# The RMS factor moved out of `h` and into the evictions, transposes inside the preceding product, other loads at the head

## The chip, the cores and the metric

The kernel runs on one core of a Trainium2 chip. The metric is device time in microseconds of one execution, the median of several runs. Engines are named as in the profile: PE is TensorE (PEld its weight loads), DVE is VectorE, ACT is ScalarE, POOL is GpSimd, SP is SyncE, which issues most DMAs.

## The reference

A trunk of two layers over 256 tokens of width 1024. Each layer is `x = x + mixer(rmsnorm(x))`, then `x = x + ffn(rmsnorm(x))`; a last `rmsnorm` ends it.

```python
def rmsnorm(x, g):
    y = xf * lax.rsqrt(jnp.mean(xf * xf, axis=-1, keepdims=True) + RMS_EPS)
    return (y * g).astype(x.dtype)
...
z = h @ w_in            # conformer value and gate, short conv B, C, x, two branch gates
a = a_val * sigmoid(a_gate);  a = causal_dwconv(a, conv_a) + bias;  a = silu(layernorm(a));  y_a = a @ w_a
u = causal_dwconv(s_c * s_x, conv_b);  y_b = (s_b * u) @ w_b
y = (sigmoid(g_a) * y_a + sigmoid(g_b) * y_b) @ w_o
```

The first layer's `ffn` is a dense SwiGLU, `(silu(h @ w1) * (h @ w3)) @ w2` with 2816 hidden columns; the second one's is a mixture of 8 experts with the top 2 of `h @ router` for each token and 3584 hidden columns each.

## The kernel before

The 256 tokens are two tiles of 128 (`t` is 0 or 1). Weights are streamed in units of 128x2048 floats (1 MB) through six `raw` buffers. Each unit is split: ScalarE copies it to a rounded high part (`hi`, L463), VectorE subtracts to get the low part (`lo`, L736; for some units POOL does this, L425), each into one of three buffers. TensorE makes three products of 128x512 for each pair of operands, high by high, high by low, low by high (L1166 to L1168), so a unit is 24 products for both tiles.

The order of work of every engine is written out by hand, and each engine works through its list in order. Semaphores join the lists: `unit_hi`, `unit_lo`, `unit_done` for units, `h_ready` for the normalised tile, `tT_done`, `tT_hi`, `tT_lo` for its transposes.

A norm (`norm` on ScalarE and on VectorE, `norm_block`) is this chain for each tile: `residual` adds the product to `x` (L768); ScalarE squares the tile and sums it (L471); VectorE makes the inverse root in nine small dependent steps (L744 to L755) and then `h = x * rstd * gain` (L757); TensorE transposes `h` in eight pieces (`transposes`, L1218); ScalarE and VectorE split the transposed tile in two halves each (L478, L774); then products start. There are five norms: norm 0 at the head, norm 1 ahead of the dense block, norm 2 ahead of layer 1's mixer, norm 3 ahead of routing and experts, and the final one. `up_by_tile` makes the first two units of a block, tile 0 first; the transposes of tile 1 stand after tile 0's first unit. The mixer ends with `w_o` in pieces of one unit and one tile (`down_tile`), the last of them tile 1 with the fourth unit; the dense block ends in the same way.

In the mixer the long convolution is made of taps: half of the channels on VectorE (L822), half with ScalarE multiplying (L514) and POOL adding (L445). They start with the transposed product of the first two column groups. In routing, VectorE makes `chosen` (the top 2 flags) from the router's product of each tile; the experts' tokens are then gathered by products of a selection matrix with `h` (`gather`, L1421).

At the head SP issues `x` tile 0, unit 0, the gain of norm 0 as a broadcast to 128 partitions, `x` tile 1, and then the units.

## Time and profile before

| | us |
|---|---|
| median of 3 runs | 1575.13 (1574.19 to 1575.35) |
| the profiled execution | 1575.36, its span 1573.5 |
| PE busy | 1507.4 (96%) |
| DVE busy | 1249.4 (79%) |
| ACT busy | 1005.3 (64%) |
| POOL busy | 182.8 (12%) |

Busy time is an average over stages; a matmul's duration in the profile contains the pipeline, so the distance from one start to the next is its pace. Times in the rows count from the span's start. A bracket at a row's end says how long the engine was idle before it and what ended the wait.

### The profile page before, as it was taken

Reading aid. Unit: us, or ns where it says so; the run is one execution under the profiler, and the core shown is the slowest. Engines: PE = TensorE matmul, PEld = TensorE weight load, DVE = VectorE, ACT = ScalarE, POOL = GpSimd, SP = SyncE. Lnnn points to the kernel's source line nnn. Section 1 sums busy time; section 2 is a strip of 40 time slices with the busy share of each in tenths; the row PEclk is TensorE's granted clock in tenths of the full one; section 3 lists DMA queues with packets and bytes.
Section 4 is the critical chain, followed back from the end, with each engine's and each line's share of the span. In section 5 each row is a group of like instructions: output and inputs, shape, how many; then the busy total and the mean of one; then the engine's idle time right before and its main releaser. Section 6 shows DMA issues by size and latency. Waiting matters only on the chain.

```text
span 1573.5 us, 19878 instructions
## 1 busy us (share of the span) xinstructions
PE 1507.4 (96%) x6922; PEld 1242.4 (79%) x6922; DVE 1249.4 (79%) x1020; ACT 1005.3 (64%) x832; POOL 182.8 (12%) x166
## 2 busy tenths in 40 slices
PE   7997899999997899999999999999999999999996
PEld 5886688887886678888888887887888888888884
DVE  5887654447787678888889889888889888888886
ACT  4774343334774457767767776777767776776774
POOL 2792100001594000000000000000000000000000
PEclk9998999999998989999999999999999999999999
DMA  9544455545653459999999999999998999999992
GB/s 352 187 161 133 161 200 187 187 161 178 206 180 118 145 180 370 374 319 361 374 328 353 380 347 335 377 350 331 376 371 315 366 376 323 366 373 319 373 365 100
DMA packets 189416, 446.91 MB, mean 284 GB/s; under 512 B 7136, under 2 KB 9232, under 8 KB 189376
## 3 DMA queue, kind: packets, MB, share of 16 engines
q1 hardware_dynamic: 188448, 444.10, 79.3%
q0 software_dynamic: 928, 2.28, 0.4%
q8 instruction: 25, 0.41, 0.1%
q14 instruction: 15, 0.12, 0.0%
HBM read 445.30 MB, written 1.05 MB: 284 GB/s over the span
## 4 chain that ended last, share of the span: by engine, by line
PE 75%; DVE 10%; issue 9%; ACT 4%; POOL 1%; DVEq 0%; DMA 0%; SPq 0%; ACTq 0%; POOLq 0%
PE ps L1166 24%; PE ps L1168 23%; PE ps L1167 23%; DVE w_lo L736 3%; ACT w_hi L463 2%; PE ps L1421 2%; PE ps L1341 2%; POOL conv_a L445 1%; DVE x L1073 1%; DVE h L757 1%; DVE ps L822 1%; DVE ln_sum L886 1%; PE ps L1218 1%; DVE newton L751 1%; ACT h L471 1%
## 5 line engine op out<-in xcount | busy, mean ns | idle before, releaser
L736 DVE TENSOR_TENSOR w_lo<-raw,w_hi 128x2048 fp32r<-128x2048 f32 x413 | 948.2, 2306 | 233.6 <-ACT w_hi L463 232.0
L463 ACT ACTIVATE w_hi<-raw 128x2048 fp32r<-128x2048 f32 x421 | 805.7, 1916 | 256.0 <-PE ps L1168 254.4
L1166 PE MATMUL ps<-w_hi,actT_hi 128*128 128x512 f32 (+1 forms) x1440 | 567.0, 394 | 12.7 <-DVE w_lo L736 7.8
L1168 PE MATMUL ps<-w_hi,actT_lo 128*128 128x512 f32 (+1 forms) x1440 | 559.7, 389 | 0.0
L1167 PE MATMUL ps<-w_lo,actT_hi 128*128 128x512 f32 (+1 forms) x1440 | 559.0, 388 | 0.0
L1166 PEld LDWEIGHTS ps<-w_hi,actT_hi 128*128 128x128 f32 x1440 | 271.5, 189 | 74.3 <-DVE w_lo L736 14.1
L1168 PEld LDWEIGHTS ps<-w_hi,actT_lo 128*128 128x128 f32 x1440 | 271.4, 188 | 56.2
L1167 PEld LDWEIGHTS ps<-w_lo,actT_hi 128*128 128x128 f32 x1440 | 271.6, 189 | 52.8
L1166 PE MATMUL ps<-w_hi,branch_hi 128*128 128x512 f32 x600 | 238.7, 398 | 15.0 <-issue 9.0
L1167 PE MATMUL ps<-w_lo,branch_hi 128*128 128x512 f32 x600 | 235.7, 393 | 0.0
L1168 PE MATMUL ps<-w_hi,branch_lo 128*128 128x512 f32 x600 | 235.6, 393 | 0.0
L1166 PEld LDWEIGHTS ps<-w_hi,branch_hi 128*128 128x128 f32 x600 | 113.8, 190 | 43.7 <-issue 15.0
L1168 PEld LDWEIGHTS ps<-w_hi,branch_lo 128*128 128x128 f32 x600 | 113.7, 189 | 24.6
L1167 PEld LDWEIGHTS ps<-w_lo,branch_hi 128*128 128x128 f32 x600 | 114.0, 190 | 21.8
L445 POOL TENSOR_TENSOR conv_a<-conv_a,h 128x256 f32<-128x256 f32 x120 | 124.9, 1083 | 0.0
L616 ACT ACTIVATE branch_hi<-ps 128x512 fp32r<-128x512 f32 (+1 forms) x68 | 39.7, 593 | 79.7 <-PE ps L1341 79.7
L610 ACT ACTIVATE gates<-ps 128x512 f32<-128x512 f32 (+1 forms) x68 | 39.7, 593 | 72.9 <-PE ps L1168 72.9
L425 POOL TENSOR_TENSOR w_lo<-raw,w_hi 128x2048 fp32r<-128x2048 f32 x8 | 38.3, 4786 | 246.1 <-ACT w_hi L463 245.7
L514 ACT ACTIVATE h<-convin_a,params 128x256 f32<-128x256 f32 x124 | 53.5, 501 | 15.9 <-POOL conv_a L445 15.9
L956 DVE TENSOR_TENSOR branch_lo<-ps,branch_hi 128x512 fp32r<-128x512 f32 (+1 forms) x68 | 45.5, 677 | 20.1 <-ACT branch_hi L616 20.1
L949 DVE TENSOR_TENSOR a_tok<-ps,gates 128x512 f32<-128x512 f32 (+1 forms) x68 | 45.5, 676 | 3.5 <-PE ps L1168 3.5
L822 DVE SCALAR_TENSOR_TENSOR ps<-convin_a,params,ps 128x256 f32<-128x256 f32 x116 | 47.3, 478 | 0.0
(149 smaller groups left out, 544.6 us busy)
## 6 DMA issues: line engine op xcount, KB each, us to landing
raw<-in_l_moe_w SPq DMA_DIRECT2D x336, 1024.0 KB, 7.1
raw<-in_l_w_in SPq DMA_DIRECT2D x36, 1024.0 KB, 5.2
raw<-in_l_ffn_w SPq DMA_DIRECT2D x33, 1024.0 KB, 5.1
raw<-in_l_w_o SPq DMA_DIRECT2D x8, 1024.0 KB, 4.9
raw<-in_l_w_b SPq DMA_DIRECT2D x4, 1024.0 KB, 4.9
raw<-in_l_w_a SPq DMA_DIRECT2D x4, 1024.0 KB, 4.9
gain<-in_l_norm POOLq DMA_DIRECT2D x3, 512.0 KB, 5.1
x<-in_x SPq DMA_DIRECT2D x2, 512.0 KB, 5.8
```

The source lines that it names most:

```text
L445: eng.tensor_tensor(acc, acc, tap(n), ALU.add).then_inc(tap_added, 1)
L463: nc.scalar.activation(w_hi[u.split][:, :], raw[u.raw][:, :], ACT.Copy).then_inc(unit_hi, 1)
L514: nc.scalar.activation(tap(n), convin_a[:, c, k:k + SEQ], ACT.Copy, scale=params[l][:, k * NC + c:k * NC + c + 1]).then_inc(tap_ready, 1)
L610: nc.scalar.activation(silu[:, t, 0:width], ps[:, 4 + t, 0:width], ACT.Silu).then_inc(silu_ready, 1)
L616: nc.scalar.activation(gT_hi[:, 0:k, P * t:P * t + P], ps[:, 4 + t, 0:width].rearrange("p (k n) -> p k n", k=k), ACT.Copy).then_inc(gT_hi_ ...
L736: nc.vector.tensor_tensor(w_lo[u.split][:, :], raw[u.raw][:, :], w_hi[u.split][:, :], ALU.subtract).then_inc(unit_lo, 1)
L822: ins_ = nc.vector.scalar_tensor_tensor(out=acc if k < KA - 1 else conv_a[:, c, :], in0=src, scalar=w, in1=acc, op0=ALU.mult, op1=ALU.add)
L949: nc.vector.tensor_tensor(g_tok[:, t, 0:width], ps[:, 6 + t, 0:width], silu[:, t, 0:width], ALU.mult).then_inc(g_ready, 1)
L956: nc.vector.tensor_tensor(gT_lo[:, 0:k, P * t:P * t + P], ps[:, 4 + t, 0:width].rearrange("p (k n) -> p k n", k=k), gT_hi[:, 0:k, P * t:P ...
L1166: mm(dst, act_hi, wh, start=start, stop=False)
L1167: mm(dst, act_hi, wl, start=False, stop=False)
L1168: return mm(dst, act_lo, wh, start=False, stop=stop)
```

## The change

`h` becomes `x * gain` (`gained`); the inverse root `rstd` is made beside it (`root`, with a semaphore `rstd_ready`) and multiplied in where products leave PSUM: as `scale` of ScalarE's activations in the mixer and the dense block, as the scalar of VectorE's products there, in the router's logits, and by a scaling of `h` on ScalarE ahead of the gather. The final norm stays as it was (`final_norm`). Transposes of tile 0 move into the middle of the last piece of the mixer and of the dense block; those of tile 1 into the middle of tile 0's second unit. POOL gives the low part of the block's second unit to VectorE, which makes it in two halves. At the head the gain is loaded as one row ahead of `x`, spread by two products with a row of ones into PSUM, and unit 0 is loaded and split in halves; `first_products` is TensorE's order there. ScalarE squares into `gates` instead of `h`.

```diff
 @@ loads at the head (SP)
+            eng.dma_start(gain[0:1, :], norms[0].rearrange("(a d) -> a d", a=1)).then_inc(first_gain_landed, 16)
             eng.dma_start(x[:, 0, :], x_rows[:, 0, :]).then_inc(x_landed[0], 16)
             for n, src in enumerate(static_units):
-                load(Unit(n), src)
                 if n == 0:
-                    load_gain(eng, 0)
+                    for half in range(2):
+                        eng.dma_start(raw[0][:, UNIT // 2 * half:UNIT // 2 * (half + 1)].rearrange("p (k n) -> p k n", k=2),
+                                      src[:, 2 * half:2 * half + 2, :]).then_inc(raw_landed[0] if half else half_landed, 16)
                     eng.dma_start(x[:, 1, :], x_rows[:, 1, :]).then_inc(x_landed[1], 16)
+                else:
+                    load(Unit(n), src)
 @@ POOL
-                if l:
-                    lo(Unit(LAYER_UNITS + 1))
...
-                if l == 0:
-                    lo(Unit(MIX_UNITS + 1))
 @@ ScalarE
-                    last = nc.scalar.activation(dst(t), ps[:, Z_BANKS[k] + t, :], func)
+                    if k == A_GATE:
+                        eng.wait_ge(rstd_ready, 2 * 2 * l + t + 1)
+                    last = nc.scalar.activation(dst(t), ps[:, Z_BANKS[k] + t, :], func,
+                                                scale=rstd[:, 4 * l + t:4 * l + t + 1])
...
+            for half in range(2):
+                part = slice(UNIT // 2 * half, UNIT // 2 * (half + 1))
+                if half:
+                    transposed_hi(0, 0)
+                eng.wait_ge(raw_landed[0] if half else half_landed, 16)
+                nc.scalar.activation(w_hi[0][:, part], raw[0][:, part], ACT.Copy).then_inc(unit_hi if half else half_hi, 1)
+            transposed_hi(0, 1)
+            hi(Unit(1))
             norm(0, 0)
-            hi(Unit(0))
-            transposed_hi(0, 0)
             norm(0, 1)
-            hi(Unit(1))
-            transposed_hi(0, 1)
             hi(Unit(2))
...
+            for t in range(TT):
+                eng.wait_ge(rstd_ready, 2 * 3 + t + 1)
+                nc.scalar.activation(h[:, t, :], h[:, t, :], ACT.Copy, scale=rstd[:, 6 + t:6 + t + 1]).then_inc(h_scaled, 1)
 @@ VectorE
+                if k:
+                    eng.wait_ge(gain_landed, 16 * k)
+                    nc.vector.tensor_tensor(h[:, t, :], x[:, t, :], gain[:, :], ALU.mult).then_inc(h_ready, 1)
+                else:
+                    eng.wait_ge(gain_spread, 1)
+                    eng.wait_ge(x_landed[t], 16)
+                    nc.vector.tensor_tensor(h[:, t, :], x[:, t, :], ps[:, 2:4, :].rearrange("p b n -> p (b n)"),
+                                            ALU.mult).then_inc(h_ready, 1)
...
             def norm_block(k, r, m):
+                u = Unit(m + 1)
                 residual(k - 1, 0, m)
-                norm(k, 0)
+                eng.wait_ge(x_ready, 4 * (k - 1) + 2)
+                gained(k, 0)
+                root(k, 0)
+                if k < 3:
+                    eng.wait_ge(raw_landed[u.raw], u.loads * 16)
+                    eng.wait_ge(unit_hi, u.n + 1)
+                    half_lo_of(u, 0)
+                transposed_lo(r, 0)
                 residual(k - 1, 1, m)
-                transposed_lo(r, 0)
-                norm(k, 1)
-                if k == 3:
+                eng.wait_ge(x_ready, 4 * (k - 1) + 4)
+                gained(k, 1)
+                if k < 3:
+                    half_lo_of(u, 1)
                     transposed_lo(r, 1)
-                else:
-                    transposed_lo(r, 1)
-                    eng.wait_ge(unit_lo, m + 2)
+                    root(k, 1)
                     lo(Unit(m + 2))
...
+                chosen_of(0)
+                transposed_lo(5, 1)
+                root(3, 1)
+                chosen_of(1)
...
+            gained(0, 0)
+            eng.wait_ge(half_landed, 16)
+            eng.wait_ge(half_hi, 1)
+            half_lo_of(Unit(0), 0)
             transposed_lo(0, 0)
-            norm(0, 1)
+            gained(0, 1)
+            eng.wait_ge(raw_landed[0], 16)
+            eng.wait_ge(unit_hi, 1)
+            half_lo_of(Unit(0), 1)
+            transposed_lo(0, 1)
             lo(Unit(1))
-            transposed_lo(0, 1)
+            root(0, 0)
+            root(0, 1)
             lo(Unit(2))
 @@ TensorE
             def up_by_tile(n, r, bank):
+                u0, u1 = Unit(n), Unit(n + 1)
+                eng.wait_ge(unit_lo, u0.n + 1)
+                eng.wait_ge(tT_lo, 4 * r + 1)
+                tile_products(u0, 0, 0, bank, range(4))
+                eng.wait_ge(tT_lo, 4 * r + 2)
+                eng.wait_ge(half_lo, {2: 2, 3: 3}[r])
+                tile_products(u1, 1, 0, bank, range(2))
+                transposes(r, 1, h_ready, norm_of(r) * TT + 2)
+                eng.wait_ge(unit_lo, u1.n + 1)
+                tile_products(u1, 1, 0, bank, range(2, 4))
+                for j, u in enumerate((u0, u1)):
+                    eng.wait_ge(tT_lo, 4 * r + 2 + j + 1)
+                    tile_products(u, j, 1, bank, range(4)).then_inc(unit_done, 1)
+
+            def first_products():
+                eng.wait_ge(first_gain_landed, 16)
+                for b in range(2):
+                    last = mm(ps[:, 2 + b, :], ones[0:1, :], gain[0:1, BANK * b:BANK * (b + 1)], start=True, stop=True)
+                last.then_inc(gain_spread, 1)
+                eng.wait_ge(pool_step, 2)
+                transposes(0, 0, h_ready, 1)
+                eng.wait_ge(half_lo, 1)
+                eng.wait_ge(tT_lo, 1)
+                tile_products(Unit(0), 0, 0, 0, range(2))
+                transposes(0, 1, h_ready, 2)
+                eng.wait_ge(unit_lo, 1)
+                tile_products(Unit(0), 0, 0, 0, range(2, 4))
+                eng.wait_ge(tT_lo, 3)
+                tile_products(Unit(0), 0, 1, 0, range(4)).then_inc(unit_done, 1)
+                eng.wait_ge(tT_lo, 4)
+                eng.wait_ge(consts_ready, 3)
+                up_unit(Unit(1), 1, 0, TT)
...
-                    last = down_tile(U + U_WO + j, act, 2 * j, t, 0, j == 0, j == 3)
+                    last = down_tile(U + U_WO + j, act, 2 * j, t, 0, j == 0, j == 3,
+                                     (lambda: transposes(3 * l + 2, 0, h_ready, (2 * l + 1) * TT + 1)) if (t, j) == (1, 3) else None)
...
+                    if isinstance(i, int) and i == 0:
+                        eng.wait_ge(h_scaled, TT)
```

## Rows read from the trace of the kernel before

**Rows 1.** Stretches: busy us of PE, PEld, DVE, ACT, POOL; granted clock; DMA share, GB/s.

```profile
150.00:200.00 50.00, 44.13 (x199) 35.15 (x198) 33.08 (x44) 21.27 (x23) 5.93 (x2) 0.97 0.47 158
190.00:192.00 2.00, 2.00 (x6) 1.54 (x5) 0.90 (x2) 1.23 (x1) 0.00 (x0) 0.50 0.41 156
1000.00:1100.00 100.00, 99.52 (x464) 82.15 (x463) 88.00 (x56) 71.21 (x50) 0.00 (x0) 1.00 0.97 351
```

**Rows 2.** TensorE's waits: total us, times, longest.

```profile
PE ps L1218 <- DVE h L757: 17.2, 7, 10.2
```

**Rows 3.** Timeline of the head: start and duration in us, instruction, idle time before it.

```profile
0.71 0.39 SPq L338 DMA_DIRECT2D x<-in_x  x1
...
4.19 1.06 ACT L471 ACTIVATE h<-x 128x1024 f32<-128x1024 f32 x1 [2.21 <-DMA x<-in_x]
...
8.75 1.28 DVE L757 SCALAR_TENSOR_TENSOR h<-x,rstd,gain 128x1024 f32<-128x1024 f32 x1 [1.50 <-DMA gain<-in_l_norm]
...
12.90 0.80 PE L1166 MATMUL ps<-w_hi,actT_hi 128*128 128x512 f32 x1 [0.77 <-DVE actT_lo L774]
```

**Rows 4.** Timeline of TensorE at norm 2.

```profile
375.20 0.50 PE L1166 MATMUL ps<-w_hi,actT_hi 128*128 128x512 f32 x1 [0.98 <-DVE actT_lo L774]
...
388.66 0.39 PE L1166 MATMUL ps<-w_hi,actT_hi 128*128 128x512 f32 x1
...
389.34 0.39 PE L1166 MATMUL ps<-w_hi,actT_hi 128*128 128x512 f32 x1
```

**Rows 5.** Timeline of TensorE at the head.

```profile
17.76 0.58 PE L1168 MATMUL ps<-w_hi,actT_lo 128*128 128x512 f32 x1
...
27.63 0.39 PE L1166 MATMUL ps<-w_hi,actT_hi 128*128 128x512 f32 x1
```

**Rows 6.** DMA issues: count, KB each, median us to landing.

```profile
out<-h SPq DMA_DIRECT2D x2, 512.0 KB, 2.6
```

**Rows 7.** Timeline of norm 3 and routing.

```profile
536.07 1.28 DVE L768 TENSOR_TENSOR x<-x,ps 128x512 f32<-128x512 f32 x2 [0.44 <-PE ps L1168]
...
547.92 1.97 PE L1218 MATMUL ps<-ident,h 128*128 128x128 f32 x8 [2.02 <-DVE h L757]
...
555.76 0.17 DVE L998 TENSOR_SCALAR chosen<-rank 128x8 f32<-128x8 f32 x1
...
558.56 6.55 PE L1421 MATMUL ps<-sel,h 128*128 128x128 f32 x32 [1.56 <-DVE sel L1049]
```

**Rows 8.** Groups by line: count, busy us, mean ns of one, idle before.

```profile
L736 DVE TENSOR_TENSOR w_lo<-raw,w_hi 128x2048 fp32r<-128x2048 f32 x413 | 948.2, 2306 | 233.6 <-ACT w_hi L463 232.0
...
L1073 DVE SCALAR_TENSOR_TENSOR x<-ps,cur_weight,x 128x512 f32<-128x512 f32 x32 | 22.4, 746 | 5.2 <-PE ps L1460 5.2
L774 DVE TENSOR_TENSOR actT_lo<-ps,actT_hi 128x512 fp32r<-128x512 f32 x24 | 15.6, 686 | 5.5 <-ACT actT_hi L478 5.5
```

**Rows 9.** Timeline of norm 1.

```profile
174.83 1.28 DVE L768 TENSOR_TENSOR x<-x,ps 128x512 f32<-128x512 f32 x2 [0.43 <-PE ps L1168]
...
177.33 0.15 DVE L744 TENSOR_SCALAR sumsq<-sumsq 128x1 f32<-128x1 f32 x1 [1.22 <-ACT h L471]
...
177.61 1.92 ACT L463 ACTIVATE w_hi<-raw 128x2048 fp32r<-128x2048 f32 x1 [0.31 <-PE ps L1168]
...
179.25 1.28 DVE L757 SCALAR_TENSOR_TENSOR h<-x,rstd,gain 128x1024 f32<-128x1024 f32 x1
...
182.66 0.50 PE L1166 MATMUL ps<-w_hi,actT_hi 128*128 128x512 f32 x1 [0.98 <-DVE actT_lo L774]
...
187.66 1.09 PE L1218 MATMUL ps<-ident,h 128*128 128x128 f32 x8 [1.94 <-DVE h L757]
...
188.50 0.51 PE L1166 MATMUL ps<-w_hi,actT_hi 128*128 128x512 f32 x1
...
198.39 0.39 PE L1166 MATMUL ps<-w_hi,actT_hi 128*128 128x512 f32 x1
```

More of the change, by code:

```diff
@@ L470, in norm @@
                     eng.wait_ge(x_ready, 4 * (k - 1) + 2 * t + 2)
-                nc.scalar.activation(h[:, t, :], x[:, t, :], ACT.Square, scale=float(D) ** -0.5,
+                squares = h[:, t, :] if k == 4 else gates[:, t, 0:D]
+                nc.scalar.activation(squares, x[:, t, :], ACT.Square, scale=float(D) ** -0.5,
                                      accum_out=sumsq[:, 2 * k + t:2 * k + t + 1]).then_inc(sumsq_ready, 1)
@@ L609, in chunk_silu @@
                 for t in range(nt):
-                    nc.scalar.activation(silu[:, t, 0:width], ps[:, 4 + t, 0:width], ACT.Silu).then_inc(silu_ready, 1)
+                    if nt == TT and isinstance(g, int) and g == 0:
+                        eng.wait_ge(rstd_ready, 2 + t + 1)
+                    nc.scalar.activation(silu[:, t, 0:width], ps[:, 4 + t, 0:width], ACT.Silu,
+                                         scale=rstd[:, 2 + t:2 + t + 1] if nt == TT else 1.0).then_inc(silu_ready, 1)
             def gT_high(g, nt, width):
@@ L737, in lo, with root @@
                                         ALU.subtract).then_inc(unit_lo, 1)
-            def norm(k, t):
+            def root(k, t):
                 s = 2 * k + t
@@ L754, in norm, with gained, half_lo_of, final_norm @@
                 done(nc.vector.tensor_scalar(w, w, -1.0, 1.5, ALU.mult, ALU.add))
-                done(nc.vector.tensor_tensor(y, y, w, ALU.mult))
-                eng.wait_ge(*((gain_landed, 16 * k) if k else (first_gain_landed, 16)))
-                nc.vector.scalar_tensor_tensor(out=h[:, t, :], in0=x[:, t, :], scalar=rstd[:, s:s + 1],
+                nc.vector.tensor_tensor(y, y, w, ALU.mult).then_inc(rstd_ready, 1)
+            def gained(k, t):
+                if k:
[6 more added lines that the diff above has]
+                                            ALU.mult).then_inc(h_ready, 1)
+            def half_lo_of(u, half):
+                part = slice(UNIT // 2 * half, UNIT // 2 * (half + 1))
+                nc.vector.tensor_tensor(w_lo[u.split][:, part], raw[u.raw][:, part], w_hi[u.split][:, part],
+                                        ALU.subtract).then_inc(unit_lo if half else half_lo, 1)
+            def final_norm(t):
+                root(4, t)
+                eng.wait_ge(rstd_ready, 2 * 4 + t + 1)
+                eng.wait_ge(gain_landed, 16 * 4)
+                nc.vector.scalar_tensor_tensor(out=h[:, t, :], in0=x[:, t, :], scalar=rstd[:, 8 + t:8 + t + 1],
                                                in1=gain[:, :], op0=ALU.mult, op1=ALU.mult).then_inc(h_ready, 1)
@@ L1177, in _, with tile_products @@
             gT = (gT_hi, gT_lo)
-            def up_by_tile(n, r, bank):
-                transposes(r, 0, h_ready, norm_of(r) * TT + 1)
-                for t in range(TT):
-                    for j in range(2):
-                        u = Unit(n + j)
-                        eng.wait_ge(tT_lo, 4 * r + 2 * t + j + 1)
-                        eng.wait_ge(unit_lo, u.n + 1)
-                        for q in range(4):
-                            last = product(ps[:, bank + t, :], stationary(act, 4 * j + q, t),
-                                           weights(u, BANK * q, BANK * (q + 1)),
-                                           start=(j == 0 and q == 0), stop=(j == 1 and q == 3))
-                        if t == TT - 1:
-                            last.then_inc(unit_done, 1)
-                        elif j == 0:
-                            transposes(r, 1, h_ready, norm_of(r) * TT + 2)
+            def tile_products(u, j, t, bank, qs):
+                for q in qs:
+                    last = product(ps[:, bank + t, :], stationary(act, 4 * j + q, t),
+                                   weights(u, BANK * q, BANK * (q + 1)),
+                                   start=(j == 0 and q == 0), stop=(j == 1 and q == 3))
+                return last
@@ L1321, in mixer, with down_tile @@
                         last.then_inc(res_tile0_done, 1)
-            def down_tile(n, left, k0, t, bank, first, final):
+            def down_tile(n, left, k0, t, bank, first, final, halfway=None):
                 u = Unit(n)
@@ L1327, in down_tile @@
                 for q in range(2):
+                    if q and halfway is not None:
+                        halfway()
                     for b in range(2):
```

55 lines of the change are left out of this document (36 added, 19 removed).

## The prediction

> **What bounds the kernel now.** I read the stretches first [rows 1]. In the expert part TensorE is busy for 99.5 of 100 us while the DMA share is 0.97: nothing is added to that part, so it costs what it costs and only shifts in time. Idle TensorE lies elsewhere: from 150 to 200 it is busy for 44.13 of 50 us, and that is where norm 1 stands. The waits of TensorE [rows 2] name the cause: 17.2 us in 7 waits end with VectorE's L757, the instruction that writes the normalised `h`. So the question is how long TensorE stands still at the head, at norm 1 (dense block), norm 2 (mixer of layer 1) and norm 3 (routing), before and after.
>
> The part between these places (two mixers, the dense chunks) follows the time at which its first products start: the tap chains on POOL and VectorE begin with the transposes that TensorE makes from its first two column groups. A gain at the head or at a norm is therefore not lost in the mixer; it moves everything behind it.
>
> **The head.** Before, `x` tile 0 is asked for at 0.71 and ScalarE starts on it at 4.19, so 512 KB land 3.48 us after the issue. `h` of tile 0 starts at 8.75, because it waits for the broadcast gain, not for the root; the first product starts at 12.90 [rows 3]. The twelfth product starts at 17.76, so the first ones are 0.43 to 0.44 apart, which is the 1.2 GHz level; at the 2.4 GHz level they are 0.227 apart (388.66 to 389.34 for three [rows 4]), so that the 24 of a unit take 5.45. The third unit (gate columns) starts at 27.63 [rows 5].
>
> After, a gain row of 4 KB goes first and TensorE spreads it with two fp32 products. No row has so small a load on SP's queue. Bounds: it can't land before its issue at 0.71 plus nothing, and not later than the 3.48 us that 512 KB took on the empty queue; the nearest row is the store of 512 KB with 2.6 us [rows 6], which I take: 3.3. The spread itself has its price from the gather, which is also fp32: 32 instructions of 128 columns in 6.55 us at 1.2 GHz [rows 7], 0.205 each; a product of 512 columns is two instructions of four times that, so both take 3.3 us. It ends at 6.6 to 6.7. VectorE then multiplies `x` by the spread gain out of PSUM. The residue L774, also out of PSUM, takes 0.686 for 128x512 [rows 8], so 1.37 for twice that: 8.1. Four transposes at the slow level (0.97, half of the eight at 547.92 [rows 7]), ScalarE's copy of 512 columns (0.6, an estimate from the 1.06 for 1024 [rows 3]) and VectorE's residue (0.69) bring the first product to 10.4, 2.5 us earlier. Six products at 0.43 end at 12.95. VectorE meanwhile makes the second residue, `h` of tile 1 (ready 12.65) and the second half of unit 0 (1.15 us, half of L736's 2.3 us [rows 8], ready 13.8), so the transposes of tile 1 follow without a wait, to 14.9. Six more products end at 17.5, twelve at the fast level at 20.2. Unit 1 is split by ScalarE (15.55 to 17.45) and VectorE (to 19.75): in time. Its 24 products end at 25.65. Unit 2 is what comes late now: the two squares on ScalarE (1.25 each with the read of the sum) and the two roots on VectorE (1.9 each, from the first small step at 177.33 to L757 at 179.25 [rows 9]) stand in front of it, and its low part is ready at 25.8. Against 27.63 that is **1.8 us** saved. Bounds: if the gain row takes the full 3.48 us, 0.9; if TensorE is at its fast level from the first transposes on, unit 2 is ready at 23.75 and the saving is 3.85.
>
> The Trainium skill, DMA: Bandwidth & Descriptors, section Anatomy of one DMA, puts the fixed cost of a transfer at about 2 us; by that the row lands at 2.7 and the head saves 2.4 (an estimate from that page). No run here shows a load that small alone.
>
> **Norm 1 (dense block).** Before [rows 9]: residual of tile 0 at 174.83, first root step 177.33, `h` at 179.25, so the transposes come only after the mixer's last product; first products at 182.66; the same wait for tile 1, whose transposes start at 187.66, 1.94 us after TensorE had nothing else. POOL (L425) makes the low part of the second unit beside it. The third unit of the block starts at 198.39.
>
> After, `h` is `x` times gain with no root in it: residual to 176.1, one product of 128x1024, priced as L757 with its 1.28, to 177.4. The last mixer piece (tile 1, fourth unit) starts its products at 177.35, and its middle is at 178.7, so the transposes inside it (0.84 us, as from 187.66 to 188.50) find `h` ready with 1.3 us to spare; the piece then ends at 180.95. VectorE makes the root (to 179.35), then waits for ScalarE's copy of the second unit (177.61 plus 1.92) and makes the half that POOL had (179.6 to 180.75), then the residues (181.4, 182.05), residual of tile 1 (183.3), its `h` (184.65), second half (185.8). TensorE starts the block at 181.45, has twelve products by 184.2, six by 185.55, transposes tile 1 to 186.4, goes on with six to 187.75, then 24 without a wait: 193.2 instead of 198.39, **5.2 us**. Of this 1.7 is the slow stretch before: after the wait of 1.94 us for `h` and its transposes the granted clock was 0.50 [rows 1], and the 36 products from 188.50 to 198.39 took 9.9 us instead of 8.2; such a wait is gone, so I count it. If the level falls all the same, 3.5 remain. What is late next is the third unit's low part, behind the second root: 192.15, still in time.
>
> **Norm 2** starts its block at 375.20, 192.54 us after norm 1's 182.66, and has no slow stretch: the third unit starts at 389.34 [rows 4]; after, 193.2 plus those 192.54 us is 385.75. **3.6 us**.
>
> **Norm 3 (routing).** Residual of tile 0 at 536.07; the second `chosen` ends at 555.93; the gather starts at 558.56 [rows 7]. After, by the same steps: first transposes inside the last piece, which ends at 542.2; residues 542.7, residual of tile 1 544.0, its `h` 545.2. Then the first `chosen` (eight small steps of about 0.21, like those of the root) to 547.0, residue of tile 1 to 548.3, second root to 550.2. The 16 router products of tile 1 start at 547.75 and take 1.8 us at the fast level and 3.3 at the slow one (0.205 each), so the second `chosen` ends between 552.0 and 553.0. Before, the transposes of tile 1 took 1.97 us for eight, which is the slow level, so the slow end is nearer: **3.2 us** (bounds 2.9 to 3.9). ScalarE's two scalings of `h` (1.06 each, as the square) end at 551.3, before the gather (about 555.4) and before the exponential is asked for.
>
> **Edits that I cost at nothing.** Evictions with a scale: on VectorE the form with a scalar takes 0.746 (L1073) where the plain one takes 0.686 (L774) for 128x512 out of PSUM [rows 8]; 0.06 us in each of some 20 instructions, 1.2 us in all, covered by products that run 5.45 us per unit meanwhile; without cover it would be those 1.2 us. ScalarE's scale from a register column costs it nothing that a row shows. The squares go to `gates` instead of `h`, the gain loads on POOL's queue wait for `h` as before and land long before the next norm. At the end, the final norm has one wait more behind its own last step, under 0.1 us.
>
> **Sum.** 1.8 + 5.2 + 3.6 + 3.2 = 13.8 us. The profiled execution took 1575.36 (span 1573.5 and 1.86 around it); 1561.6 after. The median of the runs is 0.23 lower, so **1561.4**.
>
> **Rivals.**
> (a) VectorE becomes the limit at the norms: it now does in order what POOL did beside it, and each half subtraction stands before the residues that TensorE waits for. My own chain has TensorE already 0.5 us behind it. If each semaphore step costs more than I took, 2 us return at norms 1 and 2 and 1 at routing: 1566.4. For it: the number of dependent steps; against: a half costs only 1.15 [rows 8], and the two residues that TensorE waits for were in VectorE's queue before as well.
> (b) The head gives nothing: the gain row lands late or the spread is slower, and unit 2 is late by as much: 1563.2. For it: a 3.3 us spread at the slow level now stands ahead of all; against: `h` waited until 8.75 before.
> (c) The fast level comes early: the spread gives TensorE work from 3.3 us on, so the products may find it at 2.4 GHz; head 3.85, routing 3.9, sum 16.6: 1558.6. For it: in the head before, the pace rose while products ran [rows 3, 5]; against: there are pauses of 1.4 and 0.5 us in between. The Trainium skill, TensorE: Matmul & The Clock Gate, Part 1, says that activity releases the half rate that is the default; by that this rival would hold, and the head here is where it is seen.
> (d) The change doesn't do what it says: the pause at a norm is set by residual and transposes of tile 1, and the wait for `h` only gets another name: within 3 us of before. Against: 1.9 us of root steps lie before each `h`.
> (e) Slower: TensorE takes its queue in order, and in the middle of the last piece it now waits for `h`. If that comes late, six products, the residual of tile 1 and all behind them come late. The reserve is 1.3 us; the saving is eaten when `h` is 5.9 us late at each of three norms (1.3 plus 13.8 over 3); 1 us more gives about 1578. Against: the gain tile is loaded long before, and the residual ends at 176.1.
>
> **How the numbers follow.** As forecast, 1559.5 to 1563: 0.48. (a) 0.14, (b) 0.15, (c) 0.15, (d) 0.04, (e) 0.04. About 0.2% (3.1 us) is what a measurement of this kernel can tell from no change. Faster: all but (d) and (e), 0.92; same 0.04; slower 0.04. The range takes in (a) to (c) with their bounds: 1556.5 to 1567; forecast alone 1559.5 to 1563.
>
> **What would show it.** The third unit at 25.8 in the head; eight transposes inside the mixer's last piece; TensorE's wait at the start of the dense block on a residue (L774's successor) and under 1 us; the pace 0.23 through norm 1; gather about 14 us before 558.56. Wrong it would be if TensorE waited in the middle of the last piece, if half subtractions ended its waits for over 1 us, or if the expert part were longer than before.

## The result and the profile after

| | before | after |
|---|---|---|
| median, us | 1574.79 (1574.19 to 1575.35, 4 runs) | 1560.22 (1560.05 to 1561.25, 4 runs) |
| ratio, 95% interval | | 0.9909 (0.9892 to 0.9926) |
| profiled execution, its span | 1575.36, 1573.5 | 1560.05, 1558.3 |

It is 14.6 us faster by the medians and 15.3 by the two profiled executions, of which the one before lay at the upper end of its runs and the one after at the lower end of its own; the forecast was 13.8, to 1561.4. In the changed kernel's lines the products are L1239 to L1241, `h` is L782 (head: L786), the residue of transposes L817, the residual L811, low parts L756 and (halves) L792.

TensorE's waits after (total us, times, longest), which answer to [rows 2]:

```profile
PE ps L1282 <- DMA gain<-in_l_norm: 2.3, 1, 2.3
PE ps L1531 <- DVE sel L1115: 1.9, 1, 1.9
PE ps L1239 <- DVE actT_lo L817: 1.6, 3, 0.7
...
PE ps L1319 <- DVE h L786: 1.4, 1, 1.4
PE ps L1508 <- DVE actT_lo L817: 1.2, 1, 1.2
PE ps L1319 <- DVE h L782: 1.0, 1, 1.0
```

The 17.2 us in 7 waits for `h` have become 2.4 us in 2, one at the head and one at the routing. Most of the old sum is one wait of 10.2 us, TensorE's start at the head; there TensorE now waits 2.3 us for the gain row, spreads it for 3.75 and waits 1.4 for `h`, so that little of the 10.2 is time gained. Of the 7.0 us at norms 1 to 3, 1.0 is left; the waits for residues are small too (1.6 and 1.2). The stretches that answer to [rows 1]:

```profile
150.00:200.00 50.00, 47.02 (x217) 38.35 (x217) 35.37 (x47) 23.73 (x22) 0.60 (x1) 1.00 0.58 191
...
1000.00:1100.00 100.00, 99.52 (x464) 82.03 (x463) 87.95 (x58) 70.92 (x49) 0.00 (x0) 1.00 0.97 348
```

At norm 1 TensorE is busy 2.9 us longer out of 50 and the clock is granted whole (1.00); the expert part is as it was, 99.52 of 100 us. The head, TensorE's timeline with the first `h` of VectorE, against [rows 3, 5]:

```profile
2.28 3.75 PE L1282 MATMUL ps<-gain,ones 1*128 1x512 f32 x4 [2.28 <-DMA gain<-in_l_norm]
7.43 1.94 PE L1319 MATMUL ps<-ident,h 128*128 128x128 f32 x8 [1.40 <-DVE h L786]
10.02 0.76 PE L1239 MATMUL ps<-w_hi,actT_hi 128*128 128x512 f32 x1 [0.65 <-DVE actT_lo L817]
...
14.85 0.57 PE L1240 MATMUL ps<-w_lo,actT_hi 128*128 128x512 f32 x1
...
19.61 0.47 PE L1239 MATMUL ps<-w_hi,actT_hi 128*128 128x512 f32 x1 [0.54 <-DVE w_lo L756]
...
25.31 0.50 PE L1239 MATMUL ps<-w_hi,actT_hi 128*128 128x512 f32 x1
```

```profile
6.06 1.22 DVE L786 TENSOR_TENSOR h<-x,ps 128x1024 f32<-128x1024 f32 x1 [5.95 <-PE ps L1282]
...
22.96 4.49 DVE L756 TENSOR_TENSOR w_lo<-raw,w_hi 128x2048 fp32r<-128x2048 f32 x2
```

The third unit starts at 25.31, as its low part is made (22.96 plus 2.29, so 25.25); at its pace of 0.23 TensorE would have come to it at 25.17. Norm 1, VectorE and then TensorE, and TensorE at norm 2, against [rows 9, 4]:

```profile
172.35 1.28 DVE L811 TENSOR_TENSOR x<-x,ps 128x512 f32<-128x512 f32 x2 [0.40 <-PE ps L1241]
173.67 1.23 DVE L782 TENSOR_TENSOR h<-x,gain 128x1024 f32<-128x1024 f32 x1
...
177.15 1.22 DVE L792 TENSOR_TENSOR w_lo<-raw,w_hi 128x1024 fp32r<-128x1024 f32 x1 [0.41 <-ACT w_hi L468]
178.29 1.28 DVE L817 TENSOR_TENSOR actT_lo<-ps,actT_hi 128x512 fp32r<-128x512 f32 x2
```

```profile
176.24 1.03 PE L1319 MATMUL ps<-ident,h 128*128 128x128 f32 x8
...
179.12 0.47 PE L1239 MATMUL ps<-w_hi,actT_hi 128*128 128x512 f32 x1 [0.47 <-DVE actT_lo L817]
...
183.33 1.03 PE L1319 MATMUL ps<-ident,h 128*128 128x128 f32 x8
...
191.02 0.39 PE L1239 MATMUL ps<-w_hi,actT_hi 128*128 128x512 f32 x1
...
378.67 0.39 PE L1239 MATMUL ps<-w_hi,actT_hi 128*128 128x512 f32 x1
```

Tile 0's transposes stand in the mixer's last piece without a bracket: `h` was done at 174.90, 1.3 us before them. The block starts behind a wait of 0.47 for a residue. Routing, against [rows 7]:

```profile
524.29 1.28 DVE L811 TENSOR_TENSOR x<-x,ps 128x512 f32<-128x512 f32 x2 [0.44 <-PE ps L1241]
...
541.22 0.17 DVE L1059 TENSOR_SCALAR chosen<-rank 128x8 f32<-128x8 f32 x1
```

```profile
533.30 1.29 PE L1319 MATMUL ps<-ident,h 128*128 128x128 f32 x8 [1.01 <-DVE h L782]
535.78 0.38 PE L1508 MATMUL ps<-router_parts,actT_hi 128*128 128x16 f32 x1 [1.20 <-DVE actT_lo L817]
...
544.34 5.42 PE L1531 MATMUL ps<-sel,h 128*128 128x128 f32 x32 [1.87 <-DVE sel L1115]
551.17 0.50 PE L1239 MATMUL ps<-w_hi,actT_hi 128*128 128x512 f32 x1 [1.41 <-DVE actT_lo L1121]
```

From one landmark to the next, before less after, the saving is spread as follows. The residual of norm 2 was at 367.38 before and is at 360.00; the first expert product was at 566.53.

| stretch | how measured | saved | forecast |
|---|---|---|---|
| head | third unit 27.63 to 25.31 | 2.3 | 1.8 |
| mixer 0 | residual 174.83 to 172.35, less the head's | 0.2 | 0 |
| norm 1 | third unit 198.39 to 191.02, less 2.5 | 4.9 | 5.2 |
| norm 2 | third unit 389.34 to 378.67, less 7.4 | 3.3 | 3.6 |
| mixer 1 | residual 536.07 to 524.29, less 10.7 | 1.1 | 0 |
| routing | gather 558.56 to 544.34, less 11.8 | 2.4 | 3.2 |
| gather | first expert product 566.53 to 551.17, less 14.2 | 1.1 | 0 |
| experts | profiled executions 15.3, less 15.4 | -0.1 | 0 |

### The profile page after: what moved, and what is told of

Read it like the earlier page. It is cut to its first block, busy times and chain, and to the rows that moved or that the text cites. A ratio compares the mean times of both kernels' runs of the same rounds, so it can differ in the third digit from the quotient of the medians.

```text
span 1558.3 us, 19900 instructions
## 1 busy us (share of the span) xinstructions
PE 1505.0 (97%) x6926; PEld 1239.3 (80%) x6926; DVE 1252.2 (80%) x1025; ACT 1010.8 (65%) x835; POOL 172.1 (11%) x164
## 3 DMA queue, kind: packets, MB, share of 16 engines
q0 software_dynamic: 928, 2.28, 0.5%
## 4 chain that ended last, share of the span: by engine, by line
PE 79%; DVE 9%; issue 7%; ACT 4%; POOL 1%; DVEq 0%; DMA 0%; ACTq 0%
PE ps L1239 25%; PE ps L1241 24%; PE ps L1240 24%; DVE w_lo L756 3%; ACT w_hi L468 3%; PE ps L1531 2%; PE ps L1448 2%; DVE x L1139 1%; DVE ps L873 1%; POOL conv_a L452 1%; DVE ln_sum L938 1%; PE ps L1319 0%; DVE gates L985 0%; DVE a_tok L1007 0%; DVEq L1106 0%
## 5 line engine op out<-in xcount | busy, mean ns | idle before, releaser
L756 DVE TENSOR_TENSOR w_lo<-raw,w_hi 128x2048 fp32r<-128x2048 f32 x412 | 946.0, 2306 | 222.6 <-ACT w_hi L468 220.2
L1239 PE MATMUL ps<-w_hi,actT_hi 128*128 128x512 f32 (+1 forms) x1440 | 566.6, 393 | 11.9 <-DVE w_lo L756 8.2
L1241 PE MATMUL ps<-w_hi,actT_lo 128*128 128x512 f32 (+1 forms) x1440 | 558.6, 388 | 0.0
L1239 PEld LDWEIGHTS ps<-w_hi,actT_hi 128*128 128x128 f32 x1440 | 270.9, 188 | 74.0 <-DVE w_lo L756 14.5
L1241 PEld LDWEIGHTS ps<-w_hi,actT_lo 128*128 128x128 f32 x1440 | 270.8, 188 | 56.1
L1239 PE MATMUL ps<-w_hi,branch_hi 128*128 128x512 f32 x600 | 238.3, 397 | 15.6 <-issue 9.5
L1241 PE MATMUL ps<-w_hi,branch_lo 128*128 128x512 f32 x600 | 235.0, 392 | 0.0
L1239 PEld LDWEIGHTS ps<-w_hi,branch_hi 128*128 128x128 f32 x600 | 113.5, 189 | 43.9 <-issue 15.2
L1241 PEld LDWEIGHTS ps<-w_hi,branch_lo 128*128 128x128 f32 x600 | 113.4, 189 | 24.6
L622 ACT ACTIVATE gates<-ps 128x512 f32<-128x512 f32 x56 | 33.6, 600 | 49.1 <-PE ps L1241 49.1
L523 ACT ACTIVATE h<-convin_a,params 128x256 f32<-128x256 f32 x124 | 53.5, 502 | 15.3 <-POOL conv_a L452 15.3
L1448 PEld LDWEIGHTS ps<-ident,a_tok 128*128 128x128 f32 x268 | 33.0, 140 | 7.9
L1448 PE MATMUL ps<-ident,a_tok 128*128 128x128 f32 x268 | 39.3, 272 | 0.0
```

The lines of the kernel that those rows point to most:

```text
L523: nc.scalar.activation(tap(n), convin_a[:, c, k:k + SEQ], ACT.Copy, scale=params[l][:, k * NC + c:k * NC + c + 1]).then_inc(tap_ready, 1)
L622: nc.scalar.activation(silu[:, t, 0:width], ps[:, 4 + t, 0:width], ACT.Silu, scale=rstd[:, 2 + t:2 + t + 1] if nt == TT else 1.0).then_inc ...
L756: nc.vector.tensor_tensor(w_lo[u.split][:, :], raw[u.raw][:, :], w_hi[u.split][:, :], ALU.subtract).then_inc(unit_lo, 1)
L1239: mm(dst, act_hi, wh, start=start, stop=False)
L1241: return mm(dst, act_lo, wh, start=False, stop=stop)
L1448: last = nc.tensor.transpose(ps[:, 4 + t, P * k:P * k + P], g_tok[:, t, P * k:P * k + P], ident[:, :])
```

## The experiments

Each stands against the changed kernel; ratios are to the kernel before, measured beside it. The theory is that of the prediction: `h` without the root, and transposes ahead of the block's start, take TensorE's waits at the norms; the head gains by its loads.

**The root back in `h` at norms 1 to 3**, evictions with a factor of one, transposes where the change put them.

```diff
-  tensor_tensor(h, x, gain, mult)
+  root(k, t); wait(rstd_ready); scalar_tensor_tensor(h, x, rstd, gain, mult, mult)
```

> The changed kernel with one part undone: at norms 1, 2 and 3 the inverse root is again made ahead of h and multiplied into it, and the evictions behind these norms multiply by a column of ones instead, so that their number and form stay the same. My theory: the root's 1.9 us stand again ahead of h, TensorE waits for tile 0's h in the middle of the last piece for about 1.8 us and again for tile 1's h; worked out from the changed kernel's rows this is 3.3 us at each of norms 1 and 2 and about 3.5 at routing, 10 us in all: 1570. Rival: the transposes inside the piece and the halves on VectorE carry the saving, and taking the root out of the chain is worth under 3 us: below 1563.5.

Measured: 1573.58 (1572.78 to 1574.75, 11 runs), ratio 0.9994 (0.9985 to 1.0003): 13.4 us dearer than the changed kernel, not distinguishable from before. TensorE at norm 1 and at the routing:

```profile
178.27 1.09 PE L1319 MATMUL ps<-ident,h 128*128 128x128 f32 x8 [1.78 <-DVE h L784]
186.62 1.09 PE L1319 MATMUL ps<-ident,h 128*128 128x128 f32 x8 [1.77 <-DVE h L784]
...
538.81 1.09 PE L1319 MATMUL ps<-ident,h 128*128 128x128 f32 x8 [1.78 <-DVE h L784]
547.15 1.97 PE L1319 MATMUL ps<-ident,h 128*128 128x128 f32 x8 [4.18 <-DVE h L784]
```

The transposes inside the last piece now wait for `h`, and the piece waits with them. That is the mechanism of rival (e), seen with its price: norm 1 costs 3.6 us more (residual to residual 191.23 against 187.65), norm 2 with mixer 1 5.0 (169.30 against 164.29), the routing to the second `chosen` 5.2 (22.13 against 16.93, where the kernel before had 19.69). So early transposes with a late `h` are worse than before at the routing: removing the root from `h` is what makes the new place of the transposes possible. Of the 3.4 us that I had not expected, 1.4 is a slow stretch in mixer 1 (granted clock 0.71 from 498 to 503).

**Tile 0's transposes behind the piece**, where they were before; `h` stays without the root.

```diff
-  down_tile(..., halfway=lambda: transposes(r, 0, ...))
+  down_tile(...);  ...;  transposes(r, 0, ...)      # at the block's start
```

> The changed kernel with one part undone: tile 0's transposes stand behind the last piece of the mixer and of the dense block again, not in its middle. My theory: this part is worth little, because VectorE is busy with the half subtraction until shortly before the residue could start anyway: about 0.45 us at each of norms 1 and 2 and 1.2 at routing, 2.1 in all: 1562.3. Rival: the transposes, ScalarE's copy and the residue stand open at every norm, some 2.2 us each: 1566.8.

Measured: 1563.52 (1563.14 to 1564.30, 5 runs), ratio 0.9930 (0.9916 to 0.9943), 3.3 us dearer. The wait for the residue at norm 1's block grew to 1.07:

```profile
177.55 1.03 PE L1320 MATMUL ps<-ident,h 128*128 128x128 f32 x8
179.66 0.47 PE L1239 MATMUL ps<-w_hi,actT_hi 128*128 128x512 f32 x1 [1.07 <-DVE actT_lo L817]
```

Norm 1 costs 0.7, norm 2 with mixer 1 1.5 (about 1.1 of it more products at the slow level, whose number differs between executions of the same code too), the routing 1.3. So the place of the transposes is the smaller part.

**POOL makes the second unit's low part again** at norms 1 and 2, VectorE is relieved of it. It tests rival (a).

```diff
-  half_lo_of(u, 0) ... half_lo_of(u, 1)     # VectorE
+  lo(u)                                     # POOL
```

> The changed kernel with one part undone: POOL makes the low part of the second unit at norms 1 and 2 again, in one piece, and VectorE has none of it. My theory: POOL needs 4.8 to 5.3 us from ScalarE's copy on and is ready about when TensorE comes to the second unit, while VectorE's residue comes 1 us earlier; the two cancel, and VectorE's product of x and gain (two inputs in SBUF) ends with POOL's instruction: within 1 us of the changed kernel, 1559.5 to 1561.5. Rival: moving this work off POOL is what freed the norms, worth 2 us or more at each: 1564 or more.

Measured: 1560.65 (1559.79 to 1562.15, 5 runs), ratio 0.9912 (0.9899 to 0.9926): no difference. Norm 1 187.72 against 187.65, norm 2 with mixer 1 164.28 against 164.29. In the trace one wait has taken the place of another: the wait of 0.47 for VectorE's residue is gone, and TensorE now waits for POOL's low part twelve products later.

```profile
182.11 0.47 PE L1239 MATMUL ps<-w_hi,actT_hi 128*128 128x512 f32 x1 [0.54 <-POOL w_lo L434]
```

So relieving VectorE brings nothing here; that it costs TensorE 0.47 us at the block's start in the changed kernel stays true.

**The old loads at the head**: `x` first, unit 0 whole, the gain as a broadcast of 512 KB.

```diff
-  dma(gain[0:1], norm0); dma(x0); dma(unit0, two halves)
+  dma(x0); dma(unit0); dma(gain, broadcast)
```

> The changed kernel with one part undone: the head loads x tile 0, the whole of unit 0, the broadcast gain, x tile 1 as before; there is no spread by TensorE, h is x times the gain tile, and the root stays out of h. My theory: h waits for the gain at 8.75 again, unit 2 starts at about 27.8 instead of 25.3, 2.5 us more: 1562.7. Rival: the loads give nothing, the order of ScalarE's and VectorE's work at the head is what saved 2.3 us: within 0.8 us of the changed kernel.

Measured: 1564.34 (1562.90 to 1564.51, 5 runs), ratio 0.9933 (0.9919 to 0.9946), 4.1 us dearer by the medians. In its trace the residual of norm 1 stands at 175.28 instead of 172.35, 2.9 us, and all behind it keeps its length within 0.1. The loads' part of the head is real, and it is larger than the 1.8 us forecast for the head.

**Residues ahead of the low half** on VectorE at norms 1 and 2.

```diff
-  half_lo_of(u, 0);  transposed_lo(r, 0)
+  transposed_lo(r, 0);  half_lo_of(u, 0)
```

> At norms 1 and 2 VectorE takes tile 0's residues ahead of the first half of the second unit's low part (at norm 3 nothing changes). The changed kernel showed a wait of 0.47 us of TensorE for a residue at the block's start of norm 1, because the half (1.2 us) stood ahead of the residues. Theory (the order on VectorE sets that wait): the wait goes at both norms, 2 x 0.45, about 0.9 us, 1559.3. Rival (the half low part is then late itself, and TensorE waits as long some products later, before the second unit's first half): within 0.3 us of the changed kernel's 1560.2.

Measured: 1560.28 (1560.09 to 1560.57, 4 runs), ratio 0.9908 (0.9893 to 0.9923): no change. The step did what it was for: the waits of 0.47 and 0.46 are gone in the trace, and norm 1 is 0.45 shorter. But neither theory's reason holds. Behind the wait at the layer norm's mean 12 products of mixer 1 ran at 0.43 us apiece instead of 7, and the gather took 5.99 instead of 5.42: in this trace the clock took the 0.9 us back. That the edit brought this about is not shown. Mixer 0, which lies ahead of the edit, had 13 such products instead of 9, and routing_filled (below), which up to the routing is the changed kernel itself, has the same 13 there. Behind mixer 1's wait warm_routing, also unedited up to there, has 14. The granted clock in the six us behind that wait, before, in the changed kernel and in warm_routing (columns as in [rows 1]; the third number from the end is the clock):

```profile
487.00:493.00 6.00, 5.92 (x15) 4.71 (x16) 4.10 (x4) 4.14 (x3) 0.00 (x0) 0.53 0.44 174
...
476.40:482.40 6.00, 6.00 (x21) 4.86 (x21) 4.10 (x4) 4.14 (x3) 0.00 (x0) 0.75 0.42 167
...
476.50:482.50 6.00, 5.95 (x14) 4.72 (x15) 4.09 (x4) 4.14 (x3) 0.00 (x0) 0.50 0.49 170
```

So with nothing changed ahead of it the number of slow products differs from execution to execution by up to 7, which is 1.4 us.

**Products added where TensorE waits.** They multiply old values into PSUM banks that are overwritten, so the result is the same. First each place by itself.

```diff
+  for _ in range(n): matmul(ps[:, free_bank, :], old[:, 0, 0:128], old_512, start=True, stop=True)
```

> Seventeen products of 128x512 of old values, whose results are overwritten, stand in TensorE's gaps at the routing: 3 behind tile 0's router products, 4 behind tile 1's transposes, 3 behind tile 1's router products, 7 ahead of the gather. What the kernel computes stays the same. Theory (the part of the gain at the gather that I had not forecast is the level of TensorE's clock, which fell in those gaps: tile 1's router products took 0.21 us each instead of 0.11, the gather 5.42 us in the changed kernel and 6.55 before): the router products of tile 1 take 1.8 instead of 3.4 us, the gather about 3.5 instead of 5.4, less 0.5 us that the added products overrun; about 3 us, 1557. Rival (the gather's duration is set by its own operands, VectorE's scaling or its waits): the gather stays at 5.4 us, and the added products cost 0 to 1 us, 1560.2 to 1561.2.

Measured: 1559.16 (1558.49 to 1560.37, 4 runs), ratio 0.9899 (0.9884 to 0.9914). Tile 1's router products were fast, but in the wait for the second `chosen` the level fell, and the seven products ahead of the gather ran at 0.43 and overran:

```profile
541.77 0.59 PE L1505 MATMUL ps<-chosen,before 128*128 128x8 f32 x2 [1.16 <-DVE chosen L1059]
...
542.64 3.33 PE L1499 MATMUL ps<-branch_hi 128*128 128x512 f32 x7
```

The gather took 4.54. Neither theory's time came. The gather did get shorter, against the rival, but part of it still ran slow.

> Products of 128x512 of old values, whose results are overwritten, stand in both mixers in TensorE's two waits around the mean of the layer norm: 9 before the mean, 17 behind it. What the kernel computes stays the same. In the changed kernel the first products behind that gap took 0.43 us apiece instead of 0.23: 9 of them in mixer 0 and 7 in mixer 1 (in the kernel before 11 and 13). Theory (the 1.1 us that mixer 1 gained unforecast is only that count of slow products, which shifts with the clock's phase): with the gap filled all of them run at 0.23, 9 x 0.2 + 7 x 0.2 = 3.2 us less 0.3 of overrun, about 1557.3. Rival (mixer 1's gain came from somewhere else, and the gap itself is set by VectorE and ScalarE): no more than 0.5 us either way, 1559.7 to 1560.7.

Measured: 1560.89 (1558.69 to 1562.68, 5 runs), ratio 0.9913 (0.9900 to 0.9927): no gain. The products behind the layer norm's mean did run at 0.23. In mixer 0 the saving went in the next gap (norm 2 with mixer 1 is 0.5 us shorter); TensorE, then POOL and VectorE ahead of it, in mixer 0:

```profile
138.89 0.77 PE L1239 MATMUL ps<-w_hi,branch_hi 128*128 128x512 f32 x1 [2.97 <-DVE branch_lo L967]
139.46 0.63 PE L1240 MATMUL ps<-w_lo,branch_hi 128*128 128x512 f32 x1
```

```profile
132.61 4.87 POOL L434 TENSOR_TENSOR w_lo<-raw,w_hi 128x2048 fp32r<-128x2048 f32 x1 [9.49 <-ACT w_hi L468]
```

```profile
132.35 5.68 DVE L961 TENSOR_TENSOR conv_a<-conv_a,ln_rstd 128x512 f32<-128x512 f32 x2
```

The same two instructions of VectorE (L961) take 1.29 us together in the changed kernel, where POOL's low part starts only at 134.22, behind them. With TensorE earlier, POOL's low part came earlier too and fell on them; the wait for L967 grew from 2.11 to 2.97, and the clock fell in it: seven products at 0.43.

> Fifteen small products of ones (128x128, results overwritten) stand in TensorE's gaps of the head: 6 ahead of the spread, 6 between the spread and tile 0's transposes, 3 behind these. What the kernel computes stays the same. It tests the third rival of the prediction, that the spread's work brings the fast clock early (forecast 1558.6 for that). In the changed kernel the first seven products took 0.43 us apiece and the pace fell to 0.23 only at 14.85. Theory (TensorE's chain is what ends last in the head, and its level follows its activity): the transposes of tile 1 (1.9 us) and most of the first eight products run at the fast level, 2 to 2.5 us in all, of which the wait for the second unit's low part at 19.6 gives at least 1 through; 1558 to 1559. Rival (the head is bound by the landing of the weights and VectorE's low parts: the third unit starts right as its low part ends, 25.25 and 25.31): within 0.5 us of 1560.2.

Measured: 1561.26 (1558.51 to 1562.59, 5 runs), ratio 0.9911 (0.9897 to 0.9925): no gain. Six products of ones took 2.93 us, not the 1.5 that I had reckoned, and put off spread and transposes; the third unit started at 26.55. It could not tell the theories apart.

> The residues ahead of the low half (as in residue_first), and added products of old values, whose results are overwritten, in all three waits of TensorE at the end of each mixer: 10 and 20 around the mean of the layer norm, and 11 ahead of the first product that needs the normed branch. What the kernel computes stays the same. In warm_mixer the first two gaps were filled and the first products behind them ran at 0.23 us, but the third gap grew from 2.1 to 3.0 us and the 7 products behind it took 0.43 us, so the gain was taken back there. Theory (a saving ahead of a wait lengthens the wait, and the clock falls in it; nothing else takes the gain back): with the third gap filled the two mixers end 7 x 0.2 = 1.4 us earlier each than in warm_mixer, the residues' waits bring 0.45 at each of two norms; against the changed kernel 0.7 + 0.7 + 0.9 = 2.3 us less, 1557.9. Rival (TensorE's limit in the mixers is given from elsewhere, so that a filled gap only moves the slow stretch to a later one): within 0.8 us of 1560.2.

Measured: 1557.68 (1556.76 to 1557.96, 4 runs), ratio 0.9891 (0.9876 to 0.9906), 2.5 less than the changed kernel, as the theory said. With the third gap filled, no product behind any of the gaps is slow, though POOL's low part still fell on L961, which took 5.71 us; in mixer 0:

```profile
118.83 4.92 PE L1334 MATMUL ps<-actT_hi 128*128 128x512 f32 x20
124.03 0.47 PE L1239 MATMUL ps<-w_hi,branch_hi 128*128 128x512 f32 x1 [0.28 <-issue]
...
135.47 2.65 PE L1334 MATMUL ps<-actT_hi 128*128 128x512 f32 x11
138.50 0.47 PE L1239 MATMUL ps<-w_hi,branch_hi 128*128 128x512 f32 x1 [0.37 <-issue]
```

> As warm_routing, with the added products where that run still showed waits: none behind tile 1's router products, 7 behind the first four counts (there TensorE waited 1.16 us and the clock fell), 8 ahead of the gather. What the kernel computes stays the same. Theory (with no gap left in which the clock falls, the gather runs whole at the fast level, 32 x 0.11 = 3.6 us, and starts as its selection is there, 2.8 us behind the second choice as in the changed kernel's 541.5 to 544.3 us): first expert product 3 to 3.5 us earlier against the third residual than in the changed kernel (26.9 us), about 1557. Rival (the level falls in spite of the fill, as in warm_routing, whose seven last products ran at 0.43 and overran by 1 us): 0.5 to 1.5 us, about 1559.2.

Measured: 1558.43 (1558.04 to 1559.71, 4 runs), ratio 0.9900 (0.9885 to 0.9915), 1.8 less. The gather ran whole at the fast level; third residual to first expert product took 24.70 instead of 26.88. It missed the theory's 3 us where the seven products behind the first counts ran slow and put off the second counts by 1.3:

```profile
539.04 3.22 PE L1499 MATMUL ps<-branch_hi 128*128 128x512 f32 x7
...
542.47 2.09 PE L1499 MATMUL ps<-branch_hi 128*128 128x512 f32 x8
544.40 3.75 PE L1540 MATMUL ps<-sel,h 128*128 128x128 f32 x32
```

> As warm_head with two, two and one products of ones instead of six, six and three; each of them took 0.49 us there (0.245 us in each of two records), so that the fifteen put off the spread by 1.5 us and tile 0's transposes by 2.8. What the kernel computes stays the same. In warm_head the pace fell to 0.23 us at 13.6, against 14.85 in the changed kernel, though all stood 2.8 us later. Theory (without the delay the fast level comes earlier in the work): the third unit starts 0.5 to 1.5 us earlier than at 25.31, 1558.7 to 1559.7. Rival (with so few products the level comes no earlier): 25.3 or up to 0.5 later, 1560.2 to 1560.7.

Measured: 1559.72 (1559.14 to 1561.41, 5 runs), ratio 0.9908 (0.9895 to 0.9922). In the trace the pace is 0.23 from 12.1 on and the third unit starts at 24.13, 1.2 earlier than in the changed kernel; by the residual of norm 1 0.6 of it is left (171.74), by the medians 0.5, which the runs' spread doesn't tell from nothing. Nor is the 1.2 sure to be the edit's: in the other traces of this head without added products the third unit starts between 24.62 (residue_first) and 25.51 (warm_routing).

**All of it together**, the version that the runs pointed to.

> The changed kernel with all of it together: the residues ahead of the low half, the three filled waits of each mixer (mixers_filled), the five products of ones in the head (head_few), and at the routing 3, 4, 4 and 8 added products (as routing_filled, but with 4 instead of 7 behind the first counts, where the seven ran at 0.43 us and put off the second counts by 1.3 us). What the kernel computes stays the same. Theory (the parts act on different stretches, and with the later waits filled nothing takes them back): 2.5 from mixers and residues, 1.2 from the head, 2.5 to 3 from the routing, 1553.5 to 1554.5. Rival (the gains of the single runs overlap, because a saving ahead of a gap is partly given back in the gap): the best single run's 1557.7, or up to 1 us less.

Measured: 1554.99 (1554.72 to 1555.29, 4 runs), ratio 0.9880 (0.9863 to 0.9896): 5.2 us under the changed kernel, 19.2 under the one before that ran beside it. The sum of the single runs' gains (2.5, 1.8, 0.5) is 4.8, so on the whole the gains add, against the rival, and the time lies 0.5 us above the theory's range. By the trace, head, mixers and residues gave 3.8 us up to norm 3's residual (520.50 instead of 524.29), as the theory said; the routing gave 1.3 (25.58 instead of 26.88) of the 2.5 to 3. Its counts and added products ran slow from 533.8 on, where the granted clock fell from 1.00 to 0.51. No long wait stood there: TensorE had made 16 products of only 16 columns, 0.11 us apart, behind a wait of 0.46. Why the level fell there is open.

## Why the prediction was right, and where not

**The bound**: the places were read rightly. The waits for `h` went at norms 1 to 3 (6.0 of 7.0 us), and the expert part stayed at 99.52 of 100 us. The sum of 17.2 us was no measure of the gain: 10.2 of it is the start of the program.

**Norms 1 and 2** (5.2 and 3.6) came at 4.9 and 3.3, by the steps named: transposes inside the piece with a reserve of 1.3 us, a wait of about 0.5 for a residue, no slow stretch. Where the 0.3 too much at each lies stays open. The scaled evictions, put at nothing, cost nothing that shows: from its third unit to the residual of norm 2 the dense block takes 168.99 us before and 168.98 after.

**The head** (1.8) gave 2.3. The last to come was the third unit's low part, as forecast, by 0.1 us, and 0.5 us earlier than the chain gave: the gain row landed by 2.28, 1.57 us after its issue, where I took 2.6 from the 512 KB row; the spread took 3.75 instead of 3.3. The Trainium skill, DMA: Bandwidth & Descriptors, section Anatomy of one DMA, has a fixed cost of about 2 us for a transfer that GpSimd issues, and the prediction carried it over to SP's queue; the row here was issued by SP and came sooner than that, and the measurement decides. The products' pace rose after the eighth, not after the twelfth; unit 1's wait of 0.54 for its low part absorbed part of that.

**Norm 3 and routing** (3.2) gave 2.4 to the gather: 2.8 to the second `chosen`, about the lower bound of 2.9, since tile 1's router products ran at the slow level throughout; and 0.3 went again between `chosen` and the gather. This is the term that was sized too large.

**The step that failed** is that the part between these places only shifts in time. Mixer 1 and the gather gave 1.1 us each that no step had. Both stretches follow the level of TensorE's clock: behind mixer 1's layer-norm gap 13 products ran at 0.43 before and 7 after, and the same 32 products of the gather took 5.42 us instead of 6.55. routing_filled brings the gather to 3.75 by nothing but added products in the gaps ahead, so its length is the clock's; mixers_filled and warm_mixer show the same for the products behind the gaps. Mixer 1's 1.1 us lie within what executions of the same code differ by: norm 2 with mixer 1 took 164.29 us in the changed kernel and 165.64 in warm_routing, unedited up to there (168.69 before). They are luck. The gather took 5.34 to 6.11 us in all ten traces of the changed kernel and its variants without added products at the routing, always less than the 6.55 of the one trace before; why the level rises earlier in it there is not shown.

The two profiled executions lie 15.3 us apart, 1.5 more than the forecast 13.8. These 1.5 are about the 2.2 of mixer 1 and the gather, the head's 0.5 and mixer 0's 0.2, against the 1.4 too much at norms and routing and 0.1 in the experts. That the total came so near is in part luck: errors of either sign cancelled.

**The rivals.** (a) is refuted by the changed kernel's own waits, under 0.5 us at norms 1 and 2 where (a) had 2, and pool_low shows nothing to be gained by relieving VectorE. (b) is refuted by the trace and by old_loads. (c) did not happen here: the router was slow, and the head's pace rose at 14.85. It rose at 12.1 in head_few, but that the five small products brought this about is not shown: head_few's third unit starts only 0.5 us ahead of the one in residue_first, whose head has none (24.13 against 24.62). The Trainium skill, TensorE: Matmul & The Clock Gate, Part 1, says that half rate is the default and activity releases it; by that idle gaps have a price behind them, and mixers_filled agrees (0.43 against 0.23 us per product behind the same gap). (d) is refuted by the result, and root_in_h shows that the root is what the waits were for; (e) did not occur, but root_in_h shows it to be real once `h` is 3.1 us late (1.3 of reserve, 1.8 of wait).

## What to carry to other kernels

Move a transpose or another dependent step into the product ahead only after what it waits for has been made early: here the two edits together gave about 10.6 us at three norms, and the earlier place with a late operand cost more than it gave at the routing. In a kernel with idle gaps on TensorE, a saving of under 1 us ahead of a gap can be hidden by the number of products that run at half clock behind it, which here differed by up to 7 (1.4 us) between executions of the same code; count those products in both traces, and in a second trace of the same code, before an edit is judged. Where the engine has nothing else to do, products that are thrown away in those gaps removed this (2.5 us with the two mixers' gaps and the residues, 5.2 with all places), provided every gap up to the next long run of products is filled and none overruns. At the routing the fill was not enough: in all_filled the level fell all the same behind the small router products.

## What the runs showed of the hardware

Sums and differences on VectorE with both operands in SBUF took several times as long beside POOL's subtraction. In the changed kernel, VectorE and then POOL in mixer 0:

```profile
113.88 4.67 DVE L938 TENSOR_TENSOR ln_sum<-ln_sum,ln_rstd 128x256 f32<-128x256 f32 x1
118.47 5.54 DVE L942 TENSOR_TENSOR branch_lo<-conv_b,branch_hi 128x1024 fp32r<-128x1024 f32 x1
...
126.98 0.42 DVE L952 TENSOR_TENSOR ln_sum<-a_tok 128x256 f32<-128x256 f32 x1
```

```profile
113.52 4.75 POOL L434 TENSOR_TENSOR w_lo<-raw,w_hi 128x2048 fp32r<-128x2048 f32 x1
118.43 4.49 POOL L434 TENSOR_TENSOR w_lo<-raw,w_hi 128x2048 fp32r<-128x2048 f32 x1 [0.17 <-POOL w_lo L434]
```

A sum of 128x256 takes 0.42 us alone and 4.67 beside POOL, and ends 0.3 us after POOL's first instruction; L942 ends 1.1 us after the second. The Trainium skill, SBUF — State Buffer, section Who interferes with whom, says that a VectorE instruction with two SBUF inputs contends with a GpSimd one that reads SBUF; the trace agrees (11 times as long). TensorE waits for both: 2.4 us for L938 ahead of the mean, then 4.75 us, until 124.11, for the residue that L942 writes by 124.01; mixer 1 has the same two waits. So moving POOL's two low parts away from there is the next thing to try; no run here tried it.
